# Causal mask of an attention by GpSimd's select on probabilities, where matmuls had added it to the logits

**Profiler page.** One profiled execution on the slowest core, in us unless ns is written; L12 is line 12 of the kernel. 1 busy time (PEld: TensorE's weight loads), 2 busy tenths in 40 slices (PEclk: granted clock), 3 DMA queues, 4 the chain that ended last, 5 costly groups with the idle time before them and its releaser, 6 DMA issues.

```text
span 2129.0 us, 31268 instructions; the slowest of 8 cores (2118.9 to 2129.0 us)
## 1 busy us (share of the span) xinstructions
PE 2041.8 (96%) x10112; PEld 947.7 (45%) x10112; DVE 1152.1 (54%) x1655; ACT 1048.5 (49%) x1791; POOL 164.5 (8%) x216
## 2 busy tenths in 40 slices
PE   3989998999999999999999999999999999999995
PEld 1444443444444444444444444444444444444442
DVE  1567765877578400751057676666757751155214
ACT  2879994222486411552138799822237752133211
POOL 5000121000000000000020012200000000000000
PEclk9999999999999999999999999999999999999998
DMA  9403004555355444474430211244533554457442
GB/s 180 123 9 52 8 14 70 99 108 110 99 137 141 80 80 78 103 196 80 79 80 41 41 21 21 42 88 69 99 111 100 119 119 79 75 106 195 80 79 79
DMA packets 27946, 185.88 MB, mean 87 GB/s; under 512 B 4240, under 2 KB 4368, under 8 KB 9232
## 3 DMA queue, kind: packets, MB, share of 16 engines
q0 software_dynamic: 19504, 130.20, 34.0%
q1 hardware_dynamic: 8288, 53.69, 7.0%
HBM read 282.60 MB, written 25.17 MB: 145 GB/s over the span
## 4 chain that ended last, share of the span: by engine, by line
PE 88%; DVE 4%; DMA 3%; issue 2%; ACT 2%; POOL 0%; DVEq 0%; ACTq 0%; SPq 0%; POOLq 0%
PE ps L773 21%; PE ps L784 20%; PE ps L732 14%; PE ps L709 5%; PE ps L643 5%; PE ps L694 5%; PE ps L747 5%; PE ps L762 4%; PE ps L633 3%; PE ps L609 2%; DMA ring<-w_tiles 2%; DVE xr L1346 1%; PE ps L554 1%; DMA X<-c 1%; DVE X L1255 1%
## 5 line engine op out<-in xcount | busy, mean ns | idle before, releaser
L773 PE MATMUL ps<-H,ring 128*128 128x512 bf16 x2048 | 446.6, 379 | 0.0
L784 PE MATMUL ps<-M,ring 128*128 128x512 bf16 x2048 | 444.0, 379 | 0.0
L999 ACT ACTIVATE X<-ps,bias_sb 128x512 bf16<-128x512 f32 (+3 forms) x640 | 366.1, 627 | 37.0 <-PE ps L694 15.9
L732 PE MATMUL ps<-H,ring 128*128 128x512 bf16 x1536 | 365.4, 381 | 5.9 <-ACT Y L1086 5.9
L784 PEld LDWEIGHTS ps<-M,ring 128*128 128x128 bf16 x2048 | 200.3, 98 | 241.7
L773 PEld LDWEIGHTS ps<-H,ring 128*128 128x128 bf16 x2048 | 200.3, 98 | 241.7
L1086 ACT ACTIVATE Y<-ps 128x512 f32<-128x512 f32 x192 | 113.9, 597 | 297.6 <-PE ps L732 297.5
L954 ACT ACTIVATE Y<-ps 128x512 f32<-128x512 f32 x100 | 59.2, 592 | 361.0 <-PE ps L784 361.0
L732 PEld LDWEIGHTS ps<-H,ring 128*128 128x128 bf16 x1536 | 150.5, 98 | 189.0 <-issue 10.1
L709 PE MATMUL ps<-X,M 128*128 128x512 bf16 (+3 forms) x640 | 222.3, 347 | 9.2 <-ACT X L999 8.7
L1466 DVE TENSOR_TENSOR Y<-ps,Y 128x512 f32<-128x512 f32 x192 | 131.7, 689 | 105.4 <-ACT Y L1086 104.7
(11 more groups left out here) (152 smaller groups left out, 2211.9 us busy)
## 6 DMA issues: line engine op xcount, KB each, us to landing
ring<-w_tiles POOLq DMA_DIRECT2D x94, 1024.0 KB, 8.4
X<-w_ada POOLq DMA_DIRECT2D x20, 1024.0 KB, 8.4
xmix<-M SPq DMA_DIRECT2D x4, 2048.0 KB, 10.4
xff<-X SPq DMA_DIRECT2D x4, 2048.0 KB, 7.3
X<-xmix SPq DMA_DIRECT2D x4, 2048.0 KB, 12.7
Y<-xT POOLq DMA_DIRECT2D x4, 1024.0 KB, 31.0
X<-xT SPq DMA_DIRECT2D x2, 2048.0 KB, 11.0
M<-xT SPq DMA_DIRECT2D x2, 2048.0 KB, 8.2
```

Source lines behind the costliest of these rows:

```text
L732: mm = e.matmul(out[:], lhsT=k8(s)[:, k, b * 128:(b + 1) * 128], rhs=H[:, t, k, :], start=k == 0, stop=k == KD - 1)
L773: mm = e.matmul(out[:], lhsT=k8(s)[:, k, cc * 128:(cc + 1) * 128], rhs=H[:, hf * 2 + tl, k, :], start=k == 0, stop=k == KD - 1)
L784: mm = e.matmul(out[:], lhsT=k32(s)[:, kc, :], rhs=aT(kc, tl), start=kc == 0, stop=kc == 31)
L999: e.activation(out=PT[:, n % 8, off:TT], in_=ps[n % 3][:, off:TT], func=AF.Exp, bias=bias_sb[:, g, h, j:j + 1], scale=0.125).then_inc(bank ...
```

**Timings so far.**

| | before |
|---|---|
| runs (us) | 2125.11, 2311.95, 2125.7; median 2125.7 |
| profiled execution: time of its slowest core | 2129.0 us |
| span of the 8 cores | 2118.9 to 2129.0 us |
| TensorE busy | 2041.8 us (96%) |
| VectorE busy | 1152.1 us (54%) |
| ScalarE busy | 1048.5 us (49%) |
| GpSimd busy | 164.5 us (8%), 216 instructions |
| share of TensorE in the chain that ended last | 88% |

**Task.**

```python
def forgetting_attention(q, k, v, f_logit):
    ...
    cum_f = jnp.cumsum(log_f, axis=1).transpose(0, 2, 1)
    for i in range(s // Q_BLOCK):
        ...
        logits = jnp.einsum('bhqd,bhkd->bhqk', qb, kb).astype(jnp.float32) * scale
        logits = logits + cum_f[:, :, qs:qe, None] - cum_f[:, :, None, :qe]
        causal = jnp.arange(qs, qe)[:, None] >= jnp.arange(qe)[None, :]
        logits = jnp.where(causal[None, None], logits, NEG_INF)
        p = jax.nn.softmax(logits, axis=-1).astype(v.dtype)
        outs.append(jnp.einsum('bhqk,bhkd->bhqd', p, vb))
```

**Patch.** The matmul with the mask, its two constant tiles and their loads are gone. GpSimd's `affine_select` writes zeros into the 128x128 block of `PT` above the diagonal, after the exponential. Values of a step come four steps later (`LAG`), and what follows them (the sums of the softmax, the division) as much later. GpSimd's windowed sums are cut into single operations, which start two steps later and lie between selects: one after a step with a select, two after another. The zeros in the odd heads' queries of tiles 2 and 3, one memset ahead of the attention, are two memsets at steps 32 and 40.

```diff
@@ def logits(l, n):
-                diag = j >= 4 * g
-                mm = e.matmul(out[:, off:TT], lhsT=kT[:, j // 4, h // 2, j % 4 * 128:(j % 4 + 1) * 128],
-                              rhs=q[:, h // 2, off:TT], start=True, stop=not diag)
-                if diag:
-                    mm = e.matmul(out[:, off:off + 128], lhsT=ident_bf[:], rhs=mneg_bf[:], start=False, stop=True)
-                mm.then_inc(full, 1)
+                e.matmul(out[:, off:TT], lhsT=kT[:, j // 4, h // 2, j % 4 * 128:(j % 4 + 1) * 128],
+                         rhs=q[:, h // 2, off:TT], start=True, stop=True).then_inc(full, 1)
@@ def mix_values(l, n):
-                e.wait_ge(*banks.released(("s", l, n)))
+                if j >= 4 * g:
+                    e.wait_ge(masked_ready.sem, masked_ready[l, n])
+                else:
+                    e.wait_ge(*banks.released(("s", l, n)))
@@ tensor_program, def attention(l):
-                for n in range(len(STEPS)):
+                for n in range(len(STEPS) + LAG):
                     if n + 2 < len(STEPS):
                         logits(l, n + 2)
-                    for _ in range(QUOTA[n]):
+                    for _ in range(QUOTA[n] if n < len(STEPS) else 0):
                         next(fill)
-                    mix_values(l, n)
+                    if n >= LAG:
+                        mix_values(l, n - LAG)
@@ scalar_program, def attention(l):
-                heads = {n + 2: i for i, n in HEAD_END.items()}
+                heads = {n + 2 + LAG: i for i, n in HEAD_END.items()}
@@ vector_program, def attention(l):
-                heads = {n + (3 if i < 16 else 1): i for i, n in HEAD_END.items()}
+                heads = {n + LAG + (3 if i < 16 else 1): i for i, n in HEAD_END.items()}
@@ gpsimd_program
+            def mask(l, n):
+                g, h, j = STEPS[n]
+                if j < 4 * g:
+                    return
+                off = j * 128 - g * TT
+                block = PT[:, n % 8, off:off + 128]
+                if win_ready.n:
+                    e.wait_ge(win_ready.sem, win_ready.n)
+                e.wait_ge(*banks.released(("s", l, n)))
+                e.affine_select(out=block, in_=block, pattern=[[1, 128]], compare_op=ALU.is_ge, fill=0.0, base=0,
+                                channel_multiplier=-1).then_inc(masked_ready.sem, masked_ready.mark((l, n)))
@@ gpsimd_program, def attention(l):
-                for n in range(len(STEPS)):
-                    for item in ENDS[n]:
+                sums = []
+                for n in range(len(STEPS) + 8):
+                    for item in ENDS[n] if n < len(STEPS) else ():
...
-                        elif what == "p2" and item[3] == 0:
-                            windows(l, item[1], item[2])
...
+                    for item in ENDS[n - 2] if 2 <= n < len(STEPS) + 2 else ():
+                        if item[0] == "p2" and item[3] == 0:
+                            sums.append(windows(l, item[1], item[2]))
+                    if n in (32, 40):
+                        late_query_zeros(l, (n - 32) // 8)
+                    if n < len(STEPS):
+                        mask(l, n)
+                    for _ in range(1 if n < len(STEPS) and STEPS[n][2] >= 4 * STEPS[n][0] else 2):
+                        while sums and next(sums[0], "end") == "end":
+                            sums.pop(0)
```

More of the change, by code:

```diff
@@ L23 @@
 NCON = 162
-NCON_D = 418
-CON_ID, CON_MNEG = 162, 290
-MASK_NEG = -30000.0
 CON_MASK, CON_INVW, CON_INVC = 0, 128, 130
@@ L71 @@
     matmul = activation = tensor_tensor = tensor_scalar = scalar_tensor_tensor = step
-    tensor_copy = memset = reciprocal = dma_start = step
+    tensor_copy = memset = reciprocal = dma_start = affine_select = step
 class Banks:
@@ L113 @@
 STEPS = [(g, h, j) for g in range(NT) for h in range(8) for j in range(4 * g + 4)]
+LAG = 4
 HEAD_END = {g * 8 + h: n for n, (g, h, j) in enumerate(STEPS) if j == 4 * g + 3}
@@ L286, in build_nc @@
     vecs_d = nc.dram_tensor("vecs", [DEPTH, 128, NV], F32, kind="ExternalInput").ap()
-    cons_d = nc.dram_tensor("cons", [128, NCON_D], F32, kind="ExternalInput").ap()
+    cons_d = nc.dram_tensor("cons", [128, NCON], F32, kind="ExternalInput").ap()
     w_ada_d = nc.dram_tensor("w_ada", [DEPTH, 12, 128, 4, D], F32, kind="ExternalInput").ap()
@@ L311, in build_nc @@
         cons_sb = sb("cons_sb", [128, NCON], F32)
-        ident_bf = sb("ident_bf", [128, 128], BF16)
-        mneg_bf = sb("mneg_bf", [128, 128], BF16)
         ones_bf = sb("ones_bf", [128, 128], BF16)
@@ L428, in build_nc @@
         vec_in = [Sig(sem("vec%d_in" % l)) for l in range(DEPTH)]
-        ident_in = Sig(sem("ident_in"))
-        mneg_in = Sig(sem("mneg_in"))
         wpool_in = [Sig(sem("wpool%d_in" % i)) for i in range(8)]
@@ L466, in build_nc @@
         vones_ready = Sig(sem("vones_ready"))
+        masked_ready = Sig(sem("masked_ready"))
         qzero_ready = Sig(sem("qzero_ready"))
@@ L473, in build_nc @@
         sigs = x_in + [s for pair in x_start for s in pair] + x_out + vec_in + wpool_in + ring_in + mod_in + last_start_in + [
-            cons_in, c_in, ident_in, mneg_in, wf_in, sc_ready, sqy_ready, sqx_ready, sqf_ready, sum_ready, rstd_ready, h_ready,
+            cons_in, c_in, wf_in, sc_ready, sqy_ready, sqx_ready, sqf_ready, sum_ready, rstd_ready, h_ready,
             softplus_ready, sums_ready, att_ready, relu_ready, const_ready, mod_ready, column_ready, xr_ready, h0_ready, yr_ready, x_ready, bias_ready,
-            div_ready, conv_ready, mean_ready, term_ready, merged_ready, a_ready, vones_ready, qzero_ready, qhalf_ready, half_ready, wzero_ready,
+            div_ready, conv_ready, mean_ready, term_ready, merged_ready, a_ready, vones_ready, masked_ready, qzero_ready, qhalf_ready, half_ready, wzero_ready,
             win_ready, sqy_read]
@@ L683, in logits @@
                         e.wait_ge(*banks.released(("q", l, g, c)))
-                if (l, n) == (0, 0):
-                    e.wait_ge(ident_in.sem, ident_in[0])
-                    e.wait_ge(mneg_in.sem, mneg_in[0])
                 if n == 0:
@@ L1427, in attention @@
             def attention(l):
-                heads = {n + (3 if i < 16 else 1): i for i, n in HEAD_END.items()}
-                for n in range(len(STEPS) + 4):
+                heads = {n + LAG + (3 if i < 16 else 1): i for i, n in HEAD_END.items()}
+                for n in range(len(STEPS) + LAG + 4):
                     if n < KD:
@@ L1629, in windows @@
                         win_ready.sem, win_ready.mark((l, c, t, "halo")))
+                yield
                 e.wait_ge(win_ready.sem, win_ready[l, c, t, "halo"])
@@ L1632, in windows @@
                     win_ready.sem, win_ready.mark((l, c, t, 2)))
+                yield
                 e.wait_ge(win_ready.sem, win_ready[l, c, t, 2])
                 if c == 0:
+                    e.wait_ge(masked_ready.sem, masked_ready.n)
                     e.tensor_tensor(out=w2s[hi, 3:528], in0=w1s[hi, 3:528], in1=w1s[hi, 1:526], op=ALU.add).then_inc(
@@ L1661, in query_zeros, with late_query_zeros @@
                     qzero_ready.sem, qzero_ready.mark((l, 1)))
-            def late_query_zeros(l):
-                if l > 0:
-                    e.wait_ge(x_out[3].sem, x_out[3][l - 1, "ff"])
+            def late_query_zeros(l, t):
+                if t == 0:
+                    if l > 0:
+                        e.wait_ge(x_out[3].sem, x_out[3][l - 1, "ff"])
                     e.wait_ge(xr_ready.sem, xr_ready[l, "p1", 3, KD - 1])
[L1667 to L1671, removed]
+                    e.wait_ge(qzero_ready.sem, qzero_ready[l, 1])
+                e.wait_ge(masked_ready.sem, masked_ready.n)
+                e.memset(qo_x[0:64, t, :, :].rearrange("p c n -> p (c n)"), 0.0).then_inc(
+                    qzero_ready.sem, qzero_ready.mark(l if t else (l, 2)))
+                e.wait_ge(qzero_ready.sem, qzero_ready.n)
+            def mask(l, n):
[9 more added lines that the diff above has]
+                                channel_multiplier=-1).then_inc(masked_ready.sem, masked_ready.mark((l, n)))
             def attention(l):
-                for n in range(len(STEPS)):
-                    for item in ENDS[n]:
+                sums = []
+                for n in range(len(STEPS) + 8):
+                    for item in ENDS[n] if n < len(STEPS) else ():
                         what = item[0]
@@ L1697, in gpsimd_program @@
             first_x(e, 3)
[L1698 to L1701, removed]
             e.wait_ge(wzero_ready.sem, wzero_ready[0])
@@ L1707, in gpsimd_program @@
                         wpool_in[l * 4 + g].sem, wpool_in[l * 4 + g].mark(0, 16))
-            late_query_zeros(0)
             for l in range(DEPTH):
@@ L1717, in gpsimd_program @@
                     query_zeros(l + 1)
-                    late_query_zeros(l + 1)
         def sync_program(e):
@@ L1730, in sync_program @@
```

(6 more changed lines are left out.)

**Effect.** Faster: a run takes 0.6% less time than it did.

The changed kernel takes 2113.48 us (median of five, 2113.12 to 2113.64); the kernel before took 2125.63 us. The ratio is 0.994, with a 95% interval of 0.9929 to 0.9951: 12 us less. The spans of the eight cores were 2118.9 to 2129.0 us (median 2121.7) and are 2108.3 to 2111.8 us (median 2111.4). Some executions of every kernel here have the cores of one die or of both at a lower clock and take up to a fifth longer; the times of the experiments are medians without them.

The account below looks back on a forecast made before the run. TensorE was taken to bound the kernel, ScalarE close behind. Savings of 6 us (tiles 2, 3), 4 us (tiles 0, 1) and 1 to 2 us (later values) summed to 11.5 us off, giving 2114 us, range 2103 to 2128.

Parts of the forecast that it names:

- sum of 11.5 us: Whole kernel: mask matmuls gone from all query tiles plus later values were to take 11.5 us off.
- The price of a mask matmul, 0.055 us: Both attentions: each of 256 mask matmuls holds TensorE about 0.055 us, all of them 14 us; the recorded 0.22 us is latency.
- busy 139.53 of 140 us: Late stretch of the first attention: TensorE is busy 139.53 of 140 us, ScalarE 129.44, so TensorE bounds the kernel there.
- Selects "under 1 us in all": GpSimd, both attentions: 256 added selects may stall values briefly, at a cost under 1 us in all.
- 6 of 7 us: Query tiles 2 and 3: TensorE has no idle time, so 6 of 7 us of removed mask matmuls should arrive.
- The size of a select: GpSimd: a select of 128 elements takes an estimated 0.39 us, between 0.196 us for 16 elements and 1.06 for 527.
- four selects with sums between them: GpSimd: four selects with a 1.06 us sum between them fall behind by about 3 us, so a brief stall is possible.
- Later values, "1 to 2 us more": Waits for exponentials: values four steps later put one matmul of about 0.2 us ahead of each, saving 1 to 2 us.
- Mask matmuls in tiles 0 and 1, "4 of 7 us": Query tiles 0 and 1: removed matmuls can turn into waiting for exponentials, so 4 of 7 us count as saved.

**Why the prediction was right, and which of its steps were not.**

The forecast was 2114 us, range 2103 to 2128; 2113.5 us was measured. The total is right. Its sum of 11.5 us is close to the 12 us measured because errors in its terms offset each other.

**The main cause.** The gain came mainly from query tiles 0 and 1 of both attentions, 8.0 of the 10.2 us that the stages of the median core lost, and more of it from the later values than from the missing mask matmuls. With the values four steps later and the mask matmuls kept, tiles 0 and 1 shortened by 3.0 us in each layer, compared at equal clock. With the mask matmuls simply left out and the values at their old distance they shortened by 1.4 and 1.5 us at full clock, and with both, and no select, by 4.8 us in each layer. There TensorE isn't the only limit: values wait for ScalarE's exponentials and filling matmuls for VectorE's evictions (7.5 us of such waits in layer 1 before, 9.3 us with the mask matmuls left out), so a part of what is taken off TensorE comes back as waiting. In tiles 2 and 3 the mask matmuls were worth 6.0 us, but the selects in their place cost most of it, and 1 us was left.

**The price of a mask matmul, 0.055 us: right, where TensorE is the limit.** It was read from the spacing of starts, not from the recorded 0.22 us. With the matmuls left out alone, tiles 2 and 3 shortened by 3.1 and 2.9 us, for 64 matmuls in each layer: 0.047 us each. The Trainium skill, "TensorE: Matmul & The Clock Gate", section "Wait — 56ns, not 53.3ns?", gives a start-to-start of 55.6 ns for 128 columns at full clock; by that rule, the starts in the trace of before (0.05 to 0.06 us) agree. The same overlap makes "busy 139.53 of 140 us" say less than it seems to: a matmul of 512 columns is recorded with 0.379 us and starts 0.218 us after the last, so gaps up to 0.16 us don't show as idle.

**Selects "under 1 us in all": this step failed.** The forecast gave tiles 2 and 3 "6 of 7 us" for the matmuls taken out, and the removal did give 6.0 us there. But taking the selects and their waits out of the changed kernel shortened tiles 2 and 3 by 5.8 us, of which the gates took back 2.8, and tiles 0 and 1 by 0.6 us at equal clock: 3.6 us in all, and 2.9 us by the median core's span. With matmul masks back in tiles 2 and 3 alone the kernel took 2118.3 us (0.9958 of before, against 0.994), and those tiles with their gates took only 2.65 us more than with selects, not 6.

**The size of a select was right, its place was missed.** Interpolation from a 16-element copy and a 527-element sum gave 0.39 us; the trace has 0.343 us mean and 0.292 us median. The forecast named four selects with sums between them as the risk. What happened was four sums ahead of four selects, 1.00 us once in each layer, and a select behind a weight load at the end of the attention, 1.05 us. The kernel's text showed both: GpSimd issues loads from the same queue, and a load waits for TensorE's own filling.

**Later values, "1 to 2 us more": this step failed the other way.** The forecast reasoned that a later value matmul hides only about 0.2 us at each wait, as the logits three steps on need the same exponential for their bank. The later values alone took 6.0 us off tiles 0 and 1 of the two layers at equal clock (4.55 us in the medians over the cores), and 4.95 us off the median core's span. Waits of values for exponentials in layer 1's stage went from 4.6 us in five places to none, and logits waited 1.6 us for exponentials instead (core 0).

**Mask matmuls in tiles 0 and 1, "4 of 7 us": right as a part of the change.** At equal clock they were worth 4.0 us (1.8 and 2.2) on top of the later values, and 2.9 us alone.

**TensorE's clock had no term.** In the kernel before all eight cores held the full clock through tiles 0 and 1 of layer 1; in the changed kernel six of eight had a mean of 0.98 and took 1.4 us more than the other two. On one of them TensorE waited 3.1 us for VectorE and the granted clock was 0.84 in the 5 us with the end of that wait and 0.82 in the next 5. With the mask matmuls left out alone a fall of the clock cost 1.3 to 2.9 us on five cores of layer 1, about as much as the matmuls had given or more, so that kernel's median for these tiles stayed at 88.85 us. The forecast's total is luck in this sense: the later values' term too small by 3 to 4.5 us, the selects' by 2 to 3 us, and the clock's 1.4 us, which had no term, nearly cancel.

**What else the forecast left out.** The end of the attention, in two ways. The last division is on the path into the gates: when the last select was moved ahead of the weight load, tiles 2 and 3 lost 1.45 us in each layer, the gates gained 1.5, and the kernel's ratio stayed at 0.994. And the slowest core of the kernel before waited 10.8 us there for a small load that shared the DMA engines with three large ones; loading it first brought that kernel from 2126.8 to 2125.3 us (ratio 0.9989). The changed kernel's gate stages are as even (286.4 to 286.6 us), perhaps because it delays two of the three loads. Its slowest core lies 0.95 us above its median core, where that of before lay 1.8 us above it on one chip and 3.3 us on another; that can be the rest of the 12 us.

**Not tried:** sums that start only behind a diagonal's last select, which would take the 1.00 us away; how much of the slowest core's distance was this load alone (the stage of layer 2's tiles 0 and 1 also scatters, with the clock, from 87.6 to 89.3 us in before and from 84.1 to 84.3 after); and why the clock falls on some cores and not on others. No run held the clock fixed: the comparisons at equal clock choose cores of one execution of each kernel.

**What to carry to other kernels.**

Where TensorE waits for another engine's short results, a matmul taken out is worth less than its time (1.4 of 3.5 us here), and moving the consumer further behind the producer can be worth more than the matmuls (3.0 us). Before a median of stages is read as the effect of an edit, split the cores by granted clock: here two edits looked as if they worked only together, and at equal clock they nearly added up. When work goes to an idle engine, look at what stands in that engine's queue ahead of it (long sums, loads that wait), above all at the end of a stage, and not only at its own duration. When a kernel ends with its slowest core, compare the cores' stages: a gain can be the loss of a race that only one core used to lose.

**What the runs showed of the hardware.**

A select doesn't always take the same time. Its median is 0.292 us and its longest 0.825 us, for the same 128x128 block. A long one at the end of the attention lies beside a VectorE instruction with two inputs in SBUF (timeline of the changed kernel):

```profile
332.35 0.75 DVE L1382 SCALAR_TENSOR_TENSOR Y<-Y,vec_sb 128x512 f32<-128x512 f32 x1
332.56 0.69 POOL L1682 TENSOR_SCALAR_AFFINE_SELECT X<-X 128x128 bf16<-128x128 bf16 x1
```

and so does another, earlier:

```profile
237.08 0.75 DVE L1379 SCALAR_TENSOR_TENSOR Y<-Y,vec_sb 128x512 f32<-128x512 f32 x1
237.57 0.41 POOL L1682 TENSOR_SCALAR_AFFINE_SELECT X<-X 128x128 bf16<-128x128 bf16 x1 [5.49 <-ACT X L991]
```

Both selects end 0.15 us after the VectorE instruction does (333.25 against 333.10, 237.98 against 237.83), as if held until then. The timeline of layer 1 on that core lists nine selects of 0.38 us or more by themselves (0.38 to 0.82 us). All nine end 0.14 to 0.16 us after a VectorE instruction with two inputs in SBUF, while selects beside a reciprocal or a cast from PSUM take 0.29 us. The Trainium skill, "SBUF — State Buffer", section "SBUF: two separate sides", says that a GpSimd instruction that reads SBUF and a VectorE instruction with two SBUF inputs take one pair of ports as an exclusive lock for a whole instruction; these nine agree with it, and no run here isolated it. It makes a select at the end of a stage worth up to 0.4 us more than its median.

The clock is the other one. On core 6 of the kernel before, a stand of 5.65 us was followed by some 4 us at a granted clock of 0.50 and 4 more at 0.74, and the stage took 8.7 us more than on a core without the stand: the wait cost about half as much again as it shows. A wait of 2.0 us was enough as well: on a core of the kernel without mask matmuls TensorE ran at 0.50 for some 3 us after it, and the stage took 1.6 us more than on a core that kept its clock.
